# State-space prompt scan: the decay matrix of sixteen heads is multiplied by the scores on two engines

**Profile.** How to read it: one execution, slowest core, us unless ns; L and a number is a source line. 1 busy time by engine, 2 the same in 40 slices (tenths; PEclk the granted TensorE clock), 3 DMA queues, 4 the chain that set the end, 5 groups by cost and what they waited for, 6 DMA issues and landing times. The chain is left out here.

```text
span 4254.7 us, 85312 instructions
## 1 busy us (share of the span) xinstructions
PE 4061.0 (95%) x32210; PEld 3709.3 (87%) x32210; DVE 3167.4 (74%) x6224; ACT 1440.1 (34%) x2563; POOL 1301.9 (31%) x1014
## 2 busy tenths in 40 slices
PE   8999999998769999999999997999999999999998
PEld 5998888887638979888888887999999999999998
DVE  5721425444853359888888997999999999999998
ACT  4212222211643232233368882222222222222223
POOL 5333331000112200244433333444344443344441
PEclk9999999999879999999999998999999999999999
DMA  6764674555644311244436669999999999999995
GB/s 221 230 206 177 221 240 167 221 208 167 158 154 118 134 54 41 72 144 143 143 122 223 213 219 332 299 304 299 301 297 303 300 303 300 300 299 301 302 303 190
DMA packets 532595, 928.66 MB, mean 218 GB/s; under 512 B 286848, under 2 KB 355200, under 8 KB 524816
## 3 DMA queue, kind: packets, MB, share of 16 engines
q1 hardware_dynamic: 396512, 549.91, 40.0%
q0 software_dynamic: 81056, 346.96, 24.3%
q10 hardware_dynamic: 54816, 28.85, 2.4%
HBM read 786.05 MB, written 206.30 MB: 233 GB/s over the span
## 5 line engine op out<-in xcount | busy, mean ns | idle before, releaser
L3696 POOL DMA_INDIRECT ex_rows<-expert_rows,ex_here x512 | 587.7, 1148 | 954.0 <-DVE acc_tok L3936 864.0
L3936 DVE SCALAR_TENSOR_TENSOR acc_tok<-ex_rows,ex_wsp,acc_tok 128x1024 f32<-128x1024 f32 x512 | 635.6, 1285 | 0.0
L2951 PE MATMUL ex_psa<-x_dense_high,eg_u_high 128*128 128x288 f32 x2048 | 604.3, 295 | 7.3 <-DVEq L4050 6.5
L2951 PE MATMUL ex_psa<-x_dense_low,eg_u_high 128*128 128x288 f32 x2048 | 604.4, 295 | 0.0
L2951 PE MATMUL ex_psa<-x_dense_high,eg_u_low 128*128 128x288 f32 x2048 | 604.0, 295 | 0.0
L3050 POOL TENSOR_TENSOR eg_u_low<-eg_u,eg_u_high 128x1024 fp32r<-128x1024 f32 x130 | 314.2, 2417 | 741.6 <-ACT eg_u_high L3044 741.6
L3815 ACT ACTIVATE ex_w<-ex_psa 128x288 f32<-128x288 f32 x256 | 105.4, 412 | 1057.8 <-PE ex_psa L2951 1057.8
L3728 PE MATMUL ex_pso<-ex_w_high,ex_v_high 128*128 128x288 f32 x2048 | 442.5, 298 | 18.0 <-DVE acc L3918 16.3
L3728 PE MATMUL ex_pso<-ex_w_high,ex_v_low 128*128 128x288 f32 x2048 | 440.4, 297 | 0.0
L3728 PE MATMUL ex_pso<-ex_w_low,ex_v_high 128*128 128x288 f32 x2048 | 439.1, 296 | 0.0
L3918 DVE TENSOR_TENSOR acc<-ex_pso,acc 128x576 f32<-128x576 f32 x512 | 375.7, 755 | 44.9 <-PE ex_pso L3728 44.9
(11 more groups left out here) (581 smaller groups left out, 9012.2 us busy)
## 6 DMA issues: line engine op xcount, KB each, us to landing
eg_u<-in_u SPq DMA_DIRECT2D x256, 512.0 KB, 5.2
expert_rows<-in_v SPq DMA_DIRECT2D x128, 512.0 KB, 6.8
ex_v<-in_v SPq DMA_DIRECT2D x128, 512.0 KB, 6.2
weights<-wt_stage SPq DMA_DIRECT2D x36, 1024.0 KB, 4.9
ex_g<-weights SPq DMA_DIRECT2D x128, 288.0 KB, 6.8
expert_rows<-eg_act SPq DMA_DIRECT2D x256, 128.0 KB, 1.7
proj<-in_out POOLq DMA_DIRECT2D x50, 548.5 KB, 6.1
in_w<-in_w_in SPq DMA_DIRECT2D x50, 512.0 KB, 5.1
```

The costliest lines, as they stand in the source:

```text
L2951: yield nc.tensor.matmul(out[:, 0:b - a], w[:, kc, :], half[:, kc, a:b], start=n == 0, stop=n == len(passes) - 1)
L3696: pool.indirect_dma_start(rows[i][:, :], None, table, index(here[par][:, t, j:j + 1]), element_offset=ROW_RUNS[t][0]).then_inc(s_row[i], 16)
L3936: v.scalar_tensor_tensor(out=acc_tok[:, t, :], in0=rows[i][:, at:at + D], scalar=wsp[:, i:i + 1], in1=acc_tok[:, t, :], op0=ALU.mult, op1= ...
```

**Old kernel.**

| what | value |
|---|---|
| median of three runs | 4254.23 us |
| lowest and highest of the three | 4249.76 and 4258.46 us |
| span of the profiled execution (its own time is not listed apart) | 4254.7 us |
| TensorE busy | 4061.0 us (95%) |
| VectorE busy | 3167.4 us (74%) |
| ScalarE busy | 1440.1 us (34%) |
| GpSimd busy | 1301.9 us (31%) |

**Reference program.**

```python
    cs = jnp.cumsum(a, axis=-1)
    cb = jnp.einsum('bclgn,bcsgn->bgcls', Cc, Bc)
    y_diag = jnp.einsum('bgcls,bgjcls,bcsgjp->bclgjp', cb, _seg_decay(a), X)
    decay_states = jnp.exp(cs[..., -1:] - cs)
    states = jnp.einsum('bclgn,bgjcl,bclgjp->bcgjpn', Bc, decay_states, X)
    ...
    y_off = jnp.einsum('bclgn,bcgjpn,bgjcl->bclgjp', Cc, new_states[:, :-1], jnp.exp(cs))
    y = (y_diag + y_off).reshape(Bsz, T, H, P)
    ...
    y = y + xs * D_skip.astype(f32)[:, None]
```

**Change tried.** GpSimd multiplies heads 8 to 15 of `w` by the scores of the second group, VectorE heads 0 to 7. GpSimd does this for chunk c+1 before it decays the state for chunk c, and the decay waits no longer for VectorE's `w` of chunk c+1. TensorE waits for GpSimd's half before head 8.

```diff
--- before.py
+++ after.py
@@ -1698,6 +1698,7 @@
         DF = Progress(k.sem("sp_dve_front"), "cb", "x", "xd", "end", "ce", "w")
         DB = Progress(k.sem("sp_dve_back"), "skip", "s")
         s_decay = k.sem("sp_state_decayed")
+        s_upper = k.sem("sp_upper_heads_weighted")
         tok = lambda c: slice(c * SL, (c + 1) * SL)
 
         with nc.Block() as block:
@@ -1717,12 +1718,20 @@
 
             @block.gpsimd
             def _(pool):
+                def upper_heads(c):
+                    h = c % 2
+                    pool.wait_ge(DF.sem, DF.done("cb", c))
+                    pool.wait_ge(AF.sem, AF.done("dec", c))
+                    nc.gpsimd.tensor_tensor(w[h][:, 8:16, :], w[h][:, 8:16, :], bc(cb[h][:, 1:2, :], [P, 8, SL]),
+                                            ALU.mult).then_inc(s_upper, 1)
+
+                upper_heads(0)
                 for c in range(NSC):
+                    if c + 1 < NSC:
+                        upper_heads(c + 1)
                     if c:
                         pool.wait_ge(DB.sem, DB.done("s", c - 1))
                     pool.wait_ge(DF.sem, DF.done("end", c))
-                    if c + 1 < NSC:
-                        pool.wait_ge(DF.sem, DF.done("w", c + 1))
                     pool.wait_ge(PB.sem, PB.done("y", c))
                     nc.gpsimd.tensor_tensor(S[:, :, :], S[:, :, :], bc(end[c % 2][:, :].unsqueeze(2), [P, SH, SD]),
                                             ALU.mult).then_inc(s_decay, 1)
@@ -1755,6 +1764,8 @@
                         pe.wait_ge(s_S, 1)
                     pe.wait_ge(DF.sem, DF.done("w", c))
                     for i in range(SH):
+                        if i == SH // SG:
+                            pe.wait_ge(s_upper, c + 1)
                         o_ = yv[64 * (i % 2):64 * (i % 2) + 64, i // 2, :]
                         nc.tensor.matmul(o_, xt[h][:, i, :], w[h][:, i, :], start=True, stop=False)
                         mm = nc.tensor.matmul(o_, S[:, i, :], ce[h][:, i, :], start=False, stop=True)
@@ -1815,10 +1826,8 @@
                         last = v.tensor_tensor(ce[h][:, hh, :], ce[h][:, hh, :], bc(inx[c % 3][:, 10 + g:11 + g, :], [P, 8, SL]), ALU.mult)
                     last.then_inc(*DF.inc("ce"))
                     dve.wait_ge(AF.sem, AF.done("dec", c))
-                    for g in range(SG):
-                        hh = slice(8 * g, 8 * g + 8)
-                        last = v.tensor_tensor(w[h][:, hh, :], w[h][:, hh, :], bc(cb[h][:, g:g + 1, :], [P, 8, SL]), ALU.mult)
-                    last.then_inc(*DF.inc("w"))
+                    v.tensor_tensor(w[h][:, 0:8, :], w[h][:, 0:8, :], bc(cb[h][:, 0:1, :], [P, 8, SL]),
+                                    ALU.mult).then_inc(*DF.inc("w"))
 
                 def back(c):
                     h = c % 2
```

**After the run.** About level: a run takes 0.16% more time than it did.

| what | before | after |
|---|---|---|
| median of 18 runs each | 4253.01 us | 4260.24 us |
| lowest and highest | 4248.38 and 4258.46 us | 4256.08 and 4266.58 us |
| span of the profiled execution | 4254.7 us | 4260.1 us |
| VectorE busy | 3167.4 us | 3167.6 us |
| GpSimd busy | 1301.9 us | 1333.4 us |

The ratio is 1.0016, with a 95% interval of 1.0010 to 1.0023: the change costs 7.2 us. GpSimd took over eight multiplies of 128x1024, about 9.8 us of VectorE's work, and yet VectorE is not less busy in the sum over the launch.

The account below looks back on a forecast made before the run. The prediction took the prompt scan, about 105 of 4254 us, to be bound by the input-load lap over three rotating buffers. A 4.8 us gain minus 0.4 us gave 4.4 us, hence 4250 us, range 4243 to 4257.

Parts of the forecast that it names:

- starts with VectorE's half, right after the exponential: Prompt scan: GpSimd's new multiply starts then; the decay follows, ending about 3.8 us after the exponential, against 4.5 today.
- the sum: Prompt scan: 4.8 us gained from shorter weighting minus 0.4 us for the state addition, 4.4 us or 0.10% faster.
- strongest way to the other side: Prompt scan: simultaneous large multiplies slow GpSimd and VectorE to double; about 4262 us; chance given for slower overall 0.06.
- the decay took its 1.90 us beside skip products of 0.27 us: Prompt scan: sign cited against GpSimd and VectorE slowing each other, with the caveat that those skip products read PSUM.
- GpSimd's price: Prompt scan: GpSimd's new multiply has the shape of its state decay, so it was priced at 1.90 us.
- delays the state addition: Prompt scan: the state addition moves up by 0.5 us more slowly than the skip product, costing the end about 0.4 us.
- four multiplies of 1.22 us: Prompt scan: four such VectorE multiplies in sequence from first skip product to chunk 6's, about 4.8 us earlier.
- A shorter weighting on VectorE: Prompt scan: one of two VectorE multiplies, 1.22 us, leaves each lap, bringing chunk 6's skip product about 4.8 us earlier.
- The lap of load, ScalarE, weighting and skip product: Prompt scan: with three rotating buffers, this circle to the next load takes 23 us and covers two chunks.

**Why the prediction was wrong.**

The prediction was 4250 us, with a range of 4243 to 4257: no measurable change, with a small gain. Measured were 4260.24 us against 4253.01, 7.2 us slower (ratio 1.0016, 1.0010 to 1.0023). The main cause: where VectorE reads two operands from SBUF, it and GpSimd do not run side by side, but the one that comes second stands still until the other's instruction has ended, and the change puts GpSimd's work where VectorE does just that. VectorE's half of the `w` multiply, 1.22 us of work, took 2.4 us in the mean and up to 3.4, the `ce` product went from 18.9 to 23.2 us over the scan of the prompt's chunks, and the scan itself from 107.4 to 114.6 us.

**The step that failed.** It said that GpSimd's multiply "starts with VectorE's half, right after the exponential", and the sum then let both run at their own length. The start was wrong too: it held in three of the eight chunks. In the other five the exponential was ready while VectorE was still busy, so GpSimd started 0.2 to 5.0 us before VectorE's half, beside VectorE's copy of `end` or its product of `ce`. The prediction had the collision as its strongest way to the other side, with 4262 us, close to the measured time, and dismissed it because the decay took its 1.90 us beside skip products of 0.27 us. It noted that those read PSUM, and that was the point: in the kernel before, every GpSimd operation of the scan ran beside skip products, so the rows could not show a collision. Two kernels were run in which GpSimd's multiply starts only when VectorE's product of `ce` is done, so that it meets VectorE's half of `w` alone. They differ in where the scores of VectorE's half lie. With the scores read from PSUM in place of SBUF, GpSimd's multiply beside it fell from 3.29 to 2.36 us and the scan, in one profile each, from 106.5 to 103.2 us. VectorE, which started first, took 1.22 us in both. That the rival's 4262 us came close was luck: the two engines did not both run at half speed, but one waited for the other, sometimes twice in a row.

The Trainium skill, "SBUF — State Buffer", section "SBUF: two separate sides", states that VectorE and GpSimd share a pair of ports under an exclusive lock, which one of them holds for a whole instruction; VectorE needs it in a two-port mode, or with two SBUF inputs against a GpSimd instruction that reads SBUF. This case's trace agrees: VectorE's 1.22 us multiply ended 1.1 us after GpSimd's at 3.36 us, a copy of 16 elements per partition took 2.32 us until GpSimd's end, and skip products and state additions, which read PSUM, kept their length beside GpSimd. In which mode the copy ran, no run shows.

**The wait that was dropped.** The prediction gave no price to removing the decay's wait for VectorE's `w`, and priced only the new order on GpSimd. With the wait dropped and VectorE doing all heads as before, the scan took 5.4 us more and the kernel 0.20% more (0.10 to 0.30%): the decay then fell beside VectorE's products of `ce` and `w`, and those of `w` went from 18.9 to 29.0 us over the scan. The wait looked like a needless dependence, and it held GpSimd back until VectorE reads PSUM. Moving the heads alone, with the wait kept, cost 1.8 us of scan; in whole times that is not clear of noise (ratio 1.0009, 0.9999 to 1.0019). So by the scans of one profile each, three quarters of the loss come from the wait.

**GpSimd's price.** Taken as 1.90 us from the decay of the same shape; undisturbed it is 2.36 us. The decay's second operand repeats one value over 64 elements, that of the multiply differs from element to element; whether that is the reason was not tried. In the sum 0.46 us more only delays the state addition. A slip of the sum is smaller still: four multiplies of 1.22 us are 4.9 us, not 4.8. The Trainium skill, "GPSIMD Engine Reference", section "Performance versus the Vector engine", gives 4497 ns for an fp32 addition of 2048 elements per partition; half of it, as an estimate, is 2.25 us, nearer to the measured 2.36 than the decay was.

**What held.** A shorter weighting on VectorE does bring an earlier end, where the engines do not collide. With GpSimd's decay and multiply put behind VectorE's half, beside skip product and state addition, the scan took 100.8 us, 6.6 us less than before, and the kernel 0.15% less (0.05 to 0.24%). That is more than the 4.4 us that the prediction summed, and no run shows where the rest comes from. The lap of load, ScalarE, weighting and skip product took 23.0, 26.2 and 24.9 us before and 22.2, 23.2 and 21.5 us in this version, so the lap did shorten as the prediction said, but by how much differs from lap to lap. With GpSimd's multiply beside a half of VectorE's that reads the scores from PSUM, the scan was 4.2 us shorter than before. Its closeness to 4.4 shows little: the time of the whole kernel did not move (ratio 0.9999, 0.9986 to 1.0012).

**What to carry to other kernels.**

Before giving half of a VectorE operation to GpSimd, list what VectorE does at that moment and where its operands lie: beside operations with one operand in PSUM GpSimd ran free (the scan went from 107.4 to 100.8 us), beside two SBUF operands, and beside a copy within SBUF, the engines took turns and the split cost 7.2 us. A long GpSimd operation belongs behind the last such operation, even if it could start earlier, and a wait that no data needs may be what keeps it there. When a rival is dismissed by a row, check that the row has the condition the rival needs.

**What the runs showed that was not expected.**

The wait falls on whichever engine comes second, and on very short instructions too: 0.17 us for 16 elements per partition became 2.32. The stretched time is booked as busy time, not as idle: over the scan VectorE's busy time rose from 88.1 to 94.1 us, with eight multiplies of 1.22 us fewer. That the figures for the whole launch agree, 3167.4 and 3167.6 us, is a coincidence: outside the scan, in code that the change does not touch, VectorE was about 5.7 us less busy. So the mean duration of an instruction against its undisturbed length (2396 ns against 1221) is what shows such a collision. In the changed kernel the list of waits named GpSimd for 4.1 us of VectorE's waiting, all of it before the state addition, and for none of what the multiplies and the copy lost.
